# A hybrid decoder layer on eight cores: each head's output from past tokens by scores and values instead of a state

## Chip, cores and metric
One Trainium2 chip, all eight of its cores. Each core computes 64 of the 512 tokens; the time of a run is that of the slowest core, in microseconds (us). The median of three runs of the kernel before is 364.8 us (364.54 to 365.17).

## What is computed
A decoder layer of width 1024 in float32: a norm, eight projections, two token mixers side by side, gates and an output projection, then a gated feed-forward part with short causal convolutions. The change touches one of the mixers, hgrn2, for which the reference has chunks of 32 tokens with a state that is carried on:

```
f = lb + (1.0 - lb) * sigmoid(fz)          # decay of each key channel
k = (1.0 - lb) * sigmoid(-fz)
att = where(causal, q_t @ k_t, 0)           # inside a chunk, with decays
o_intra = att @ v
o = q_c @ s                                 # from all chunks before
s = s * d_c + kd_c @ v_c
```

There are 8 heads, each with 128 key and 128 value channels. The output of a token is the sum over all tokens up to it of (query, key with the decay between them) times the value.

## The kernel before, in words
**Tokens.** A core holds a window of T = 512 tokens that ends with its own 64 (OWN), preceded by zeros where the window begins ahead of the sequence. The 64 own tokens and 2 before them (HALO) are the M = 66 tokens whose outputs are needed; the PRE = 446 tokens before them only feed the mixers. In tiles of 128 tokens the past is three full tiles and a last one of LAST = 62 tokens. Feature-major tensors have 128 channels in the partitions and tokens along the free side.

**The loop over heads** (L1451, j = 0 to 7) sets the order on TensorE (PE). For each head it makes, from tile P_j (weights split in a high and a low part), the product FZ over all 512 tokens (`over_tokens(..., 0)`, L1356, L1357, L1360), then `gate(j - 1)` (L1406 to L1408) and `outputs(j - 1)`, then the product XA (`over_tokens(..., 1)`), the turn of the keys `keys_turned(j)` (L1416), the sum of squares `summed(j - 1)` (L1445), and then a filler out of SLOTS (L41): a projection for the own tokens, for which weights are streamed past 32-column tiles of the array. `own_rounds` (L1264) computes 64 tokens with 512 columns of weights moving, `halo_rounds` (L1274) the 2 halo tokens with 256. Heads 1, 2, 5 and 6 have one half of a projection as filler, heads 0 and 4 a whole one (`own_whole`), head 3 the second half of the values (`v_product`, L1248 to L1253), and head 7 none, but the first rounds of za in its place (L1481 to L1487). `attend(j)` stands between own rounds and halo rounds of the filler.

**A head's output.** `decays` on VectorE (DVE) scans the decays: `dec` for the past tokens, up to the first of the 66, and `pq`, `xx`, `rx` for the 66. GpSimd (POOL) makes the decayed keys in k_t (L567, `kd_ready`) and q_in, k_in and q_pre (L576 to L580, `in_ready`). PE turns the decayed keys to token-major (L1416); ScalarE (ACT) copies them to kd_tm (L772, `kt_read`). `attend` sums keys by values over the four tiles of tokens, in two halves of 64 key channels (L1429), to kv, the state ahead of the 66 tokens, and makes the scores of the 66 tokens among themselves (L1432). `state(j)` on DVE copies kv to s_0 (L1063, `s_ready`) and the masked scores to att (L1065). One head later `outputs` makes att by values (L1438) and s_0 by q_pre (L1439) into o_p, which ACT reads (L689, L693).

**Weights.** SyncE (SP) issues all transfers in one queue, in the order of LOAD; each tile of 1 MB waits until its slot of the ring is free (L467 to L480). The slot R_V lies over the values of heads 0 to 3 in v_tm and waits for `kv_done` (L473); its first tile is gB1a, with P7 behind it. Ahead of tile up2a, SP waits for `kv_done`, `v_moved` and `o_done` (L512 to L514) and loads x and gains again. P7's end (`tile_done`) frees the slots of six tiles.

**What waits for what around the change.** ACT's sigmoid that writes k_t of the next head waits for `kt_done` (L743), ACT's kd_tm copy for `kt_done` and `kv_done` (L769 to L771), with `o_log`, `root` and `xc_hi` behind it on ACT. DVE's `state(j)` is the last step of head j, ahead of `decays(j + 1)`. POOL's q_in waits for `att_done` and `o_done` (L574, L575).

Of the kernel before, what the change touches and what calls it, by code (L numbers as in the profile page):

```python
# [9 lines left out]
ACT = mybir.ActivationFunctionType  # L10

CORES = 8
P = 128
# [3 lines left out]
HEADS = KD  # L17
NT = T // P
# [8 lines left out]
M = OWN + HALO  # L27
PRE = T - M
MID = M // 2
LAST = PRE - (NT - 1) * P  # L30
# [122 lines left out]
def layer(nc, x, mask_in, wts, par, lru, gains, out):  # L153
    ctx = ExitStack()
    with ctx:
# [12 lines left out]
        def new(name, shape, dt=F32):  # L168
            t = at(name, shape, dt, top[0])
            top[0] += size(shape)  # L170
            return t
# [11 lines left out]
        def sem(name):  # L183
            return ctx.enter_context(nc.semaphore(name))
# [17 lines left out]
        ident = new("ident", [P, P])  # L202
# [38 lines left out]
        start, start_end = over(off_st)  # L241
# [17 lines left out]
        k_t = new("k_t", [P, T])  # L259
        f_t = new("f_t", [P, T])  # L260
        dec = f_t
        kd_tm = new("kd_tm", [P, NT, P])
        off_xc = top[0]
        xc = [new(f"xc{s}", [P, T]) for s in range(2)]
        xc_hi = new("xc_hi", [P, T], F32R)
# [4 lines left out]
        q_in = new("q_in", [P, M])  # L270
        k_in = new("k_in", [P, M])
        q_pre = new("q_pre", [P, M])
        s_0 = new("s_0", [P, P])
        att = new("att", [P, M])
        off_l = top[0]
        l_r = new("l_r", [P, T])
# [30 lines left out]
        B_FZ, B_XA, B_OWN, B_HALO, B_KT, B_S, B_R, B_I = range(8)  # L307
        B_TURN = [0, 4, 0, 4]
        B_GAIN = 6
        kv = bank[B_S][:, 0:P]  # L310
        att_p = bank[B_S][0:M, P:P + M]
        o_p = bank[B_S][:, 2 * P:2 * P + M]
        o_sum = bank[B_R][:, 0:M]
# [41 lines left out]
        rx_ready = sem("rx_ready")  # L355
        kd_ready = sem("kd_ready")
        in_ready = sem("in_ready")
        kt_done = sem("kt_done")
        kt_read = sem("kt_read")
        kv_done = sem("kv_done")  # L360
        s_ready = sem("s_ready")
        att_done = sem("att_done")
        att_ready = sem("att_ready")
        o_done = sem("o_done")
# [98 lines left out]
        @block.sync  # L463
        def _(sp):
            def tile(n):

                slot, m = RAW_SLOT[n], RAW_PRIOR[n]  # L467
                if m in SPLIT:
                    sp.wait_ge(lo_ready, n_split(m + 1))
                elif m >= 0:  # L470
                    sp.wait_ge(tile_done, m + 1)
                elif slot == R_V:
                    sp.wait_ge(kv_done, HEADS // 2)  # L473
                elif slot in (R_PART0, R_PART0_TOO):
                    sp.wait_ge(tile_done, TILE[f"P{HEADS - 2}"] + 1)
                elif slot in (R_PART1, R_PART1_TOO, R_H, R_H2, R_H3, R_H4):
                    sp.wait_ge(tile_done, LAST_P + 1)
                elif slot in (R_LRU, R_LRU_TOO):
                    sp.wait_ge(gates_done, 2 * HEADS)
                sp.dma_start(w_raw[slot][:, :], wts[n]).then_inc(w_landed[slot], 16)  # L480

            def window(t):
                sp.dma_start(x_in[:, t, :], x[P * t:P * t + P, :]).then_inc(x_landed[t], 16)

            window(0)
            sp.dma_start(g_row[:, :], gains[G_PRE:G_PRE + 1, :]).then_inc(g_pre_landed, 16)
            tile(LOAD[0])
            window(1)
            tile(LOAD[1])
            window(2)  # L490
            window(3)
            sp.dma_start(pv[:, :], par).then_inc(par_landed, 16)
            tile(LOAD[2])
            tile(LOAD[3])
            sp.dma_start(lru_w[:, :, :, :].rearrange("p a b c -> p (a b c)"), lru).then_inc(lru_landed, 16)
            sp.dma_start(valid[:, :], mask_in.to_broadcast([P, T])).then_inc(mask_landed, 16)

            def by_halves(dst, src, done):
                for c in range(2):
                    sp.dma_start(dst[OWN * c:OWN * c + OWN, own_of], src(OWN, HALF * c, HALF)).then_inc(done, 16)  # L500

            def by_quarters(dst, src, done):
                for q in range(4):
                    sp.dma_start(dst[Q * q:Q * q + Q, :], src(Q, QUART * q, QUART)).then_inc(done, 16)

            def gain(g):
                return lambda n, c, w: gains[g:g + 1, c:c + w].to_broadcast([n, w])

            for n in LOAD[4:]:
                if n == TILE["up2a"]:  # L510

                    sp.wait_ge(kv_done, HEADS)  # L512
                    sp.wait_ge(v_moved, 32)
                    sp.wait_ge(o_done, HEADS)  # L514
                    by_halves(x_own, lambda n, c, w: x[PRE + HALO:T, c:c + w], x_again)
                    by_quarters(x_halo, lambda n, c, w: x[PRE:PRE + Q, c:c + w], x_again)
                    for g, t in ((G_POST, g_post), (G_PREF, g_pref)):
                        by_halves(t, gain(g), g_late_landed)
                        by_quarters(t[:, halo_of], gain(g), g_late_landed)
                if n == TILE["up6a"]:  # L520

                    by_halves(g_postf, gain(G_POSTF), g_postf_landed)
                tile(n)
            sp.wait_ge(x2_ready, 1)
            for b in range(2):
                sp.dma_start(out[:, HALF * b:HALF * b + HALF], x_own[OWN * b:OWN * b + OWN, :]).then_inc(stored, 16)
            sp.wait_ge(stored, 2 * 16)
# [57 lines left out]
        def _(act):  # L585
# [139 lines left out]
            for j in range(HEADS):  # L725
# [14 lines left out]
                act.wait_ge(fz_done, j + 1)  # L740
                if j:
                    act.wait_ge(in_ready, 5 * j)
                    act.wait_ge(kt_done, j)  # L743
                A(k_t[:, :], bank[B_FZ][:, :], ACT.Sigmoid, scale=-1.0).then_inc(sg_ready, 1)  # L744
                if j == 0:
                    evacuate_turned("q", q_fm)
# [19 lines left out]

                if j == 3:
                    split_hi(TILE["v1b"])
                act.wait_ge(kt_done, j + 1)  # L769
                if j:  # L770
                    act.wait_ge(kv_done, j)  # L771
                A(kd_tm[:, :, :].rearrange("p a b -> p (a b)"), bank[B_KT][:, :], ACT.Copy).then_inc(kt_read, 1)  # L772
                if j:
                    o_log(j - 1)
                    root(j - 1)
# [95 lines left out]
        def _(dve):  # L871
# [184 lines left out]

            def state(j):

                dve.wait_ge(kv_done, j + 1)
                dve.wait_ge(att_done, j + 1)  # L1060
                if j:
                    dve.wait_ge(o_done, j)
                V.tensor_copy(s_0[:, :], kv).then_inc(s_ready, 1)  # L1063
                dve.wait_ge(consts_made, ALL_CONSTS)
                V.copy_predicated(out=att[0:M, :], mask=amask[0:M, :].bitcast(U32), data=att_p).then_inc(att_ready, 1)  # L1065

# [42 lines left out]
            yb_make(1)  # L1109

            dve.wait_ge(in_ready, 5 * HEADS)
            dve.wait_ge(kt_done, HEADS)
            dve.wait_ge(own_read, READ["gB~"])
            dve.wait_ge(za_own, 1)
            V.tensor_tensor(mix_t[:, own_of], bank[2][:, :], sig_a[:, own_of], ALU.mult).then_inc(za_gated, 1)
# [94 lines left out]
        def _(pe):  # L1210
# [196 lines left out]
                    MM(bank[b][:, :], hi, xc_lo[:, :], start=False, stop=False)  # L1407
                    MM(bank[b][:, :], lo, xc_hi[:, :], start=False, stop=True).then_inc(gates_done, 1)  # L1408

            def keys_turned(j):  # L1410
                pe.wait_ge(kd_ready, j + 1)
                if j:
                    pe.wait_ge(kt_read, j)
                for t in range(NT):
                    n = P if t < NT - 1 else LAST
                    ins = nc.tensor.transpose(bank[B_KT][0:n, P * t:P * t + P], k_t[:, P * t:P * t + n], ident[:, :])  # L1416
                ins.then_inc(kt_done, 1)

            def attend(j):

                pe.wait_ge(kt_read, j + 1)
                if j:
                    pe.wait_ge(o_read, j)
                    pe.wait_ge(s_ready, j)
                    pe.wait_ge(att_ready, j)
                for t in range(NT):
                    n = P if t < NT - 1 else LAST
                    for rows in (slice(0, P // 2), slice(P // 2, P)):
                        ins = MM(kv[rows, :], kd_tm[0:n, t, rows], v_tm[0:n, j, t, :], start=t == 0, stop=t == NT - 1)  # L1429
                ins.then_inc(kv_done, 1)  # L1430
                pe.wait_ge(in_ready, 5 * j + 5)
                MM(att_p, k_in[:, :], q_in[:, :], start=True, stop=True).then_inc(att_done, 1)  # L1432

            def outputs(j):
                pe.wait_ge(att_ready, j + 1)
                pe.wait_ge(s_ready, j + 1)
                pe.wait_ge(v_moved, 16 if j < HEADS // 2 else 32)
                MM(o_p, v_own[0:M, P * j:P * j + P], att[0:M, :], start=True, stop=False)  # L1438
                MM(o_p, s_0[:, :], q_pre[:, :], start=False, stop=True).then_inc(o_done, 1)  # L1439

            def summed(j):

# [8 lines left out]
            for j in range(HEADS):  # L1451
# [7 lines left out]
                    outputs(j - 1)  # L1459
                    pe.wait_ge(conv_step, LRU_TAPS * j)  # L1460
                over_tokens(bank[B_XA][:, :], j, 1).then_inc(tile_done, 1)
                keys_turned(j)
                if j:
                    summed(j - 1)
                if len(SLOTS[j]) == 2:
                    w = SLOTS[j][0][:-1]
                    own_whole(w, PRIOR[w], between=lambda: attend(j))
                    continue
                for i, f in enumerate(SLOTS[j]):
                    if f == "v1":  # L1470
                        v_product(1, ("ogT0", "ogT1"), after=lambda: attend(j))
                    else:
                        own_product(f[:-1], f[-1], PRIOR[f[:-1]], between=None if i else lambda: attend(j))

            j = HEADS - 1
            zaa, zab, zba, zbb = (tiles_of(w, h) for w in ("za", "zb") for h in "ab")
# [27 lines left out]
            halo_rounds(zbb, yb, KT, zb_halo, False, False, range(KT - 1))  # L1504

            pe.wait_ge(mix_made, 1)
            pe.wait_ge(kt_read, HEADS)
            pe.wait_ge(o_read, HEADS)
            turn_own((4, 5), mix_t).then_inc(mix_turned, 1)
            halo_rounds(zbb, yb, KT, zb_halo, False, True, [KT - 1]).then_inc(tile_done, 2)  # L1510
# [192 lines left out]
```

## Time and profile before
| | |
|---|---|
| median of 3 runs | 364.8 us |
| the profiled execution | 364.55 us |
| its span on the slowest core (core 6) | 362.8 us |
| spans of the eight cores | 361.1 to 362.8 us |
| busy: PE, DVE, ACT, POOL | 352.9, 177.1, 148.4, 43.5 us |
| DMA traffic | 86.72 MB, mean 239 GB/s |

The span is the time from the first to the last instruction of one execution; the time of that execution has 1.75 us more around it. Busy time of an engine that another one waits for says more than its share: PE's products are pipelined, so one product's duration is longer than the time until the next one starts. The chain in order of time gives the latter.

### The profile page before, as it was taken

The page shows a single profiled execution, that of the slowest core. Times are in us where ns is not written, and L with a number is a line of the kernel's source. Part 1 is how long each engine was busy: PE and PEld are TensorE (multiplying, and loading weights), DVE is VectorE, ACT ScalarE, POOL GpSimd, SP SyncE. Part 2 cuts the span into 40 slices and gives each one's busy share as a digit, 9 for nine tenths or more (in the row PEclk, how much of TensorE's full clock was granted, in tenths as well). Part 3 has the DMA queues.
Part 4 walks back from the last instruction along what each step waited for, and adds up shares of the span by engine and source line. Part 5 has one row for each costly group of instructions (what it writes and reads, how often), then busy time and mean ns, then how long its engine had stood idle before and what let it go on. Part 6 is the DMA issues. An engine that isn't in the chain of part 4 may idle for free.

```text
span 362.8 us, 7012 instructions; the slowest of 8 cores (361.1 to 362.8 us)
## 1 busy us (share of the span) xinstructions
PE 352.9 (97%) x2917; PEld 212.4 (59%) x2917; DVE 177.1 (49%) x372; ACT 148.4 (41%) x256; POOL 43.5 (12%) x79
## 2 busy tenths in 40 slices
PE   6899999999999999999999999999999999999993
PEld 3778467377585787886485776854434444346331
DVE  1775725306958476047528377464532255333701
ACT  3563521037474671276265573646001432223211
POOL 1001003006041140005004050301000000000000
PEclk9999999999999999999999999999999999999997
DMA  7999869468363605042395727979999999999991
GB/s 205 327 304 288 316 240 314 153 201 264 139 211 116 233 15 217 2 121 126 118 300 181 248 85 231 342 244 315 286 351 349 320 375 338 310 338 323 339 343 34
DMA packets 14056, 86.72 MB, mean 239 GB/s; under 512 B 1719, under 2 KB 2759, under 8 KB 4040
## 3 DMA queue, kind: packets, MB, share of 16 engines
q1 hardware_dynamic: 13474, 86.00, 70.9%
q8 instruction: 23, 0.38, 0.4%
q10 hardware_dynamic: 550, 0.27, 0.3%
q14 instruction: 9, 0.07, 0.1%
HBM read 85.73 MB, written 0.26 MB: 237 GB/s over the span
## 4 chain that ended last, share of the span: by engine, by line
PE 93%; DMA 4%; ACT 1%; DVE 1%; SPq 0%; issue 0%; ACTq 0%
PE bank L1264 25%; PE bank L1274 13%; PE bank L1356 9%; PE bank L1360 8%; PE bank L1357 8%; PE bank L1618 5%; PE bank L1253 4%; DMA w_raw<-weights_dram 4%; PE bank L1248 4%; PE bank L1249 4%; PE bank L1429 3%; PE bank L1406 1%; PE bank L1368 1%; PE bank L1408 1%; PE bank L1407 1%; PE bank L1600 1%
## 5 line engine op out<-in xcount | busy, mean ns | idle before, releaser
L1356 PE MATMUL bank<-h_hi,w_hi 128*128 128x512 f32 x128 | 52.0, 406 | 0.0
L1357 PE MATMUL bank<-h_lo,w_hi 128*128 128x512 f32 x128 | 50.4, 394 | 0.0
L1264 PE MATMUL bank<-w_raw,g_f 128*32 128x512 f32 x320 | 36.3, 594 | 0.0
L1264 PE MATMUL bank<-w_raw,h_own 128*32 128x512 f32 x320 | 36.2, 595 | 0.0
L876 DVE TENSOR_TENSOR w_lo<-w_raw,w_hi 128x2048 fp32r<-128x2048 f32 x12 | 27.4, 2286 | 14.6 <-ACT w_hi L594 14.6
L1360 PE MATMUL bank<-h_hi,w_lo 128*128 128x512 f32 x128 | 32.3, 395 | 0.0
L1356 PEld LDWEIGHTS bank<-h_hi,w_hi 128*128 128x128 f32 x128 | 24.1, 188 | 8.0 <-issue 2.9
L981 DVE TENSOR_SCALAR f_t<-k_t,hc 128x512 f32<-128x512 f32 x8 | 3.9, 487 | 50.5 <-ACT k_t L744 50.5
L567 POOL TENSOR_TENSOR k_t<-k_t,f_t 128x445 f32<-128x445 f32 x8 | 8.3, 1040 | 161.9 <-DVE f_t L986 161.9
L1360 PEld LDWEIGHTS bank<-h_hi,w_lo 128*128 128x128 f32 x128 | 24.1, 188 | 5.7
L1248 PE MATMUL bank<-w_hi,h_hi 128*128 128x512 f32 x64 | 26.4, 412 | 1.0 <-ACT w_hi L594 1.0
L1357 PEld LDWEIGHTS bank<-h_lo,w_hi 128*128 128x128 f32 x128 | 24.1, 188 | 4.9
L1249 PE MATMUL bank<-w_hi,h_lo 128*128 128x512 f32 x64 | 25.7, 401 | 0.0
L1006 DVE SCALAR_TENSOR_TENSOR xc<-bank,pv,xc 128x512 f32<-128x512 f32 (+3 forms) x32 | 23.9, 747 | 3.0 <-PE bank L1360 2.1
L594 ACT ACTIVATE w_hi<-w_raw 128x2048 fp32r<-128x2048 f32 x11 | 21.1, 1916 | 9.6 <-DMA w_raw<-weights_dram 5.0
L1173 DVE TENSOR_SCALAR u_c<-bank,pv 128x64 f32<-128x64 f32 x22 | 6.5, 338 | 33.0 <-ACT u_c L842 33.0
L1264 PEld LDWEIGHTS bank<-w_raw,h_own 128*32 128x32 f32 x320 | 9.5, 109 | 19.6 <-issue 19.1
L1264 PEld LDWEIGHTS bank<-w_raw,g_f 128*32 128x32 f32 x320 | 9.8, 110 | 18.8 <-issue 17.9
L1618 PE MATMUL bank<-w_raw,yf 128*64 128x512 f32 x88 | 19.4, 596 | 0.0
L1274 PE MATMUL bank<-w_raw,h_own 128*32 128x256 f32 x320 | 18.6, 380 | 0.0
L1274 PE MATMUL bank<-w_raw,g_f 128*32 128x256 f32 x320 | 18.2, 379 | 0.0
L1182 DVE SCALAR_TENSOR_TENSOR u_c<-bank,pv,u_c 128x64 f32<-128x64 f32 x88 | 17.8, 275 | 0.0
(222 smaller groups left out, 534.5 us busy)
## 6 DMA issues: line engine op xcount, KB each, us to landing
w_raw<-weights_dram SPq DMA_DIRECT2D x77, 1024.0 KB, 15.0
x_in<-x_dram SPq DMA_DIRECT2D x4, 512.0 KB, 11.9
lru_w<-lru_w_dram SPq DMA_DIRECT2D x1, 1024.0 KB, 21.2
v_own<-v_tm ACTq DMA_DIRECT2D x2, 132.0 KB
valid<-there_dram SPq DMA_DIRECT2D x1, 256.0 KB, 23.4
x_own<-x_dram SPq DMA_DIRECT2D x2, 128.0 KB, 14.3
g_post<-gains_dram SPq DMA_DIRECT2D x2, 128.0 KB, 12.5
g_pref<-gains_dram SPq DMA_DIRECT2D x2, 128.0 KB, 10.7
```

What stands on the lines that cost most here:

```text
L594: A(w_hi[PART_SLOT[n]][:, :], w_raw[RAW_SLOT[n]][:, :], ACT.Copy).then_inc(hi_ready, 1)
L876: V.tensor_tensor(w_lo[PART_SLOT[n]][:, :], w_raw[RAW_SLOT[n]][:, :], w_hi[PART_SLOT[n]][:, :].bitcast(F32), ALU.subtract).then_inc(lo_rea ...
L1006: V.scalar_tensor_tensor(out=xc[j % 2][:, step:T], in0=bank[B_XA][:, 0:T - step], scalar=pcol(j, LRU_TAPS - 1 - step), in1=xc[j % 2][:, st ...
L1182: V.scalar_tensor_tensor(out=uc[:, v, :], in0=src[:, t:t + OWN], scalar=col(pv, O_FFN + FPB * (4 * g + v) + t), in1=uc[:, v, :], op0=ALU.m ...
L1248: MM(psum, xh, part_of(w_hi, n, k), start=first, stop=False)
L1249: return MM(psum, xl, part_of(w_hi, n, k), start=False, stop=False)
L1264: ins = MM(acc[Q * q:Q * q + Q, :], x[:, k0 + k, t:t + Q], w_raw[RAW_SLOT[tiles[q // 2]]][:, HALF * k:HALF * k + HALF], start=first and k ...
L1274: ins = MM(acc[Q * q:Q * q + Q, :], x[:, k0 + k, 0:Q], w_raw[RAW_SLOT[tiles[q // 2]]][:, c:c + QUART], start=first and k == 0, stop=last a ...
L1356: MM(psum, part_of(w_hi, k), h_hi[:, k, :], start=k == 0, stop=False)
L1357: MM(psum, part_of(w_hi, k), h_lo[:, k, :], start=False, stop=False)
L1360: ins = MM(psum, part_of(w_lo, k), h_hi[:, k, :], start=False, stop=k == KD - 1)
L1618: ins = MM(bank[2][OWN * b:OWN * b + OWN, :], yf[:, kb, :], w_raw[RAW_SLOT[n]][:, HALF * (2 * b + k):HALF * (2 * b + k) + HALF], start=kb ...
```

## The change
The past tokens no longer pass through a state. The decayed keys (feature-major, as POOL leaves them) are multiplied by the decayed queries q_pre, tile by tile of tokens: four products of 128 tokens by 66 queries, side by side in one bank (pre_p). DVE copies the 4 x 66 columns to a_pre, and `outputs` multiplies v_tm by a_pre over the four tiles, in the same sum as att by values. The turn of the keys, its copy on ACT, the product of keys and values, and s_0 go. `attend(j)` stands behind the filler's halo rounds in all heads but 3 and 7, where its place stays. The semaphores kt_done, kt_read, kv_done and s_ready go; pre_ready is new; waits for the others are placed as the diff shows.

```diff
-        kd_tm = new("kd_tm", [P, NT, P])
+        a_pre = new("a_pre", [P, NT, M])
...
-        kv = bank[B_S][:, 0:P]
+        pre_p = bank[B_KT][:, 0:NT * M]
...
                 elif slot == R_V:
-                    sp.wait_ge(kv_done, HEADS // 2)
+                    sp.wait_ge(o_done, HEADS // 2)
...
-                    sp.wait_ge(kv_done, HEADS)
                     sp.wait_ge(v_moved, 32)
                     sp.wait_ge(o_done, HEADS)
...
                 if j:
                     act.wait_ge(in_ready, 5 * j)
-                    act.wait_ge(kt_done, j)
+                    act.wait_ge(att_done, j)
                 A(k_t[:, :], bank[B_FZ][:, :], ACT.Sigmoid, scale=-1.0).then_inc(sg_ready, 1)
...
-                act.wait_ge(kt_done, j + 1)
-                if j:
-                    act.wait_ge(kv_done, j)
-                A(kd_tm[:, :, :].rearrange("p a b -> p (a b)"), bank[B_KT][:, :], ACT.Copy).then_inc(kt_read, 1)
...
             def state(j):
 
-                dve.wait_ge(kv_done, j + 1)
                 dve.wait_ge(att_done, j + 1)
                 if j:
                     dve.wait_ge(o_done, j)
-                V.tensor_copy(s_0[:, :], kv).then_inc(s_ready, 1)
+                V.tensor_copy(a_pre[:, :, :].rearrange("p t m -> p (t m)"), pre_p).then_inc(pre_ready, 1)
...
-            def keys_turned(j):
+            def attend(j):
+
                 pe.wait_ge(kd_ready, j + 1)
-                if j:
-                    pe.wait_ge(kt_read, j)
+                pe.wait_ge(in_ready, 5 * j + 5)
+                if j:
+                    pe.wait_ge(o_read, j)
+                    pe.wait_ge(pre_ready, j)
+                    pe.wait_ge(att_ready, j)
+                for t in range(NT):
+                    MM(pre_p[:, M * t:M * t + M], k_t[:, P * t:P * t + P], q_pre[:, :], start=True, stop=True)
+                MM(att_p, k_in[:, :], q_in[:, :], start=True, stop=True).then_inc(att_done, 1)
+
+            def outputs(j):
+                pe.wait_ge(att_ready, j + 1)
+                pe.wait_ge(pre_ready, j + 1)
+                pe.wait_ge(v_moved, 16 if j < HEADS // 2 else 32)
+                MM(o_p, v_own[0:M, P * j:P * j + P], att[0:M, :], start=True, stop=False)
                 for t in range(NT):
                     n = P if t < NT - 1 else LAST
-                    ins = nc.tensor.transpose(bank[B_KT][0:n, P * t:P * t + P], k_t[:, P * t:P * t + n], ident[:, :])
-                ins.then_inc(kt_done, 1)
...
-                for t in range(NT):
-                    n = P if t < NT - 1 else LAST
-                    for rows in (slice(0, P // 2), slice(P // 2, P)):
-                        ins = MM(kv[rows, :], kd_tm[0:n, t, rows], v_tm[0:n, j, t, :], start=t == 0, stop=t == NT - 1)
-                ins.then_inc(kv_done, 1)
...
-                MM(o_p, s_0[:, :], q_pre[:, :], start=False, stop=True).then_inc(o_done, 1)
+                    ins = MM(o_p, v_tm[0:n, j, t, :], a_pre[0:n, t, :], start=False, stop=t == NT - 1)
+                ins.then_inc(o_done, 1)
...
                 over_tokens(bank[B_XA][:, :], j, 1).then_inc(tile_done, 1)
-                keys_turned(j)
                 if j:
                     summed(j - 1)
                 if len(SLOTS[j]) == 2:
                     w = SLOTS[j][0][:-1]
-                    own_whole(w, PRIOR[w], between=lambda: attend(j))
+                    own_whole(w, PRIOR[w])
+                    attend(j)
                     continue
...
-                        own_product(f[:-1], f[-1], PRIOR[f[:-1]], between=None if i else lambda: attend(j))
+                        own_product(f[:-1], f[-1], PRIOR[f[:-1]])
+                        attend(j)
...
-            pe.wait_ge(kt_read, HEADS)
+            pe.wait_ge(pre_ready, HEADS)
```

## Rows read from the trace of the kernel before

**Rows 1.** The page, busy time, share and instructions of each engine
```profile
PE 352.9 (97%) x2917; PEld 212.4 (59%) x2917; DVE 177.1 (49%) x372; ACT 148.4 (41%) x256; POOL 43.5 (12%) x79
```

**Rows 2.** Waits between 60 and 235 us: in total, times, longest
```profile
PEld bank L1264 <- issue: 14.6, 49, 0.3
```

**Rows 3.** Busy by stretch: engines (x), then granted clock, DMA share, GB/s
```profile
100.00:235.00 135.00, 135.00 (x880) 96.61 (x879) 76.29 (x120) 71.72 (x106) 29.18 (x47) 1.00 0.48 168
...
262.00:356.00 94.00, 93.98 (x1081) 39.39 (x1075) 34.06 (x139) 23.45 (x65) 0.00 (x0) 1.00 0.98 331
```

**Rows 4.** Timeline of weight loads at the end: start, length, idle before
```profile
354.07 0.14 PEld L1618 LDWEIGHTS bank<-w_raw,yf 128*64 128x64 f32 x2 [0.29 <-issue]
354.98 0.20 PEld L1618 LDWEIGHTS bank<-w_raw,yf 128*64 128x64 f32 x4 [0.77 <-DMA w_raw<-weights_dram]
```

**Rows 5.** SP's issues of weight tiles from 150, 165 and 225 us on
```profile
L480 SPq DMA_DIRECT2D w_raw<-weights_dram x2: 327/387/447, 157.2 to 157.6; - x2
...
L480 SPq DMA_DIRECT2D w_raw<-weights_dram x5: 327/328/1143, 171.1 to 181.7; - x5
...
L480 SPq DMA_DIRECT2D w_raw<-weights_dram x6: 327/483/2016, 235.9 to 239.8; - x6
```

**Rows 6.** Chain in order of time, heads 1 and 2: start, us, what
```profile
103.85 0.22 PE bank L1439 x2
104.07 0.29 PE bank L1356
104.36 0.23 PE bank L1357
...
113.88 1.17 PE bank L1429 x16
115.06 0.26 PE bank L1432 x2
115.32 1.86 PE bank L1274 x32
117.18 0.43 PE bank L1356
```

**Rows 7.** The same chain in head 7
```profile
235.84 0.44 PE bank L1416 x4
...
244.92 0.17 PE bank L1438 x2
...
248.89 1.73 PE bank L1274 x32
```

**Rows 8.** The same chain, single pieces of the whole span
```profile
123.49 0.42 PE bank L1406
...
144.42 0.29 PE bank L1248
...
195.09 3.57 PE bank L1264 x32
...
298.32 3.43 PE bank L1264 x32
```

**Rows 9.** Groups by form: busy us, mean ns | idle before, releaser
```profile
L1438 PEld LDWEIGHTS bank<-att,v_own 66*128 66x128 f32 x16 | 3.0, 190 | 0.7
...
L1439 PEld LDWEIGHTS bank<-q_pre,s 128*128 128x128 f32 x16 | 2.4, 191 | 0.0
...
L1432 PEld LDWEIGHTS bank<-q_in,k_in 128*66 128x66 f32 x16 | 1.6, 136 | 1.4 <-issue 1.4
L1429 PEld LDWEIGHTS bank<-v_tm,kd_tm 62*64 62x64 f32 x32 | 1.6, 131 | 1.4 <-issue 1.4
...
L1416 PEld LDWEIGHTS bank<-ident,k_t 128*62 128x62 f32 x8 | 0.9, 109 | 0.0
...
L957 DVE COPY h_own<-bank 128x264 f32<-128x264 f32 x2 | 0.8, 424 | 0.0
```

**Rows 10.** Timeline of DVE in head 7
```profile
242.41 0.28 DVE L1063 COPY s<-bank 128x128 f32<-128x128 f32 x1
```

More of the change, by code:

```diff
@@ L272, in layer @@
         q_pre = new("q_pre", [P, M])
-        s_0 = new("s_0", [P, P])
         att = new("att", [P, M])
@@ L357, in layer @@
         in_ready = sem("in_ready")
[L358 to L361, printed above, removed]
+        pre_ready = sem("pre_ready")
         att_done = sem("att_done")
@@ L1111, in _ @@
             dve.wait_ge(in_ready, 5 * HEADS)
-            dve.wait_ge(kt_done, HEADS)
+            dve.wait_ge(o_done, HEADS)
             dve.wait_ge(own_read, READ["gB~"])
@@ L1408, in gate @@
                     MM(bank[b][:, :], lo, xc_hi[:, :], start=False, stop=True).then_inc(gates_done, 1)
-            def keys_turned(j):
+            def attend(j):
                 pe.wait_ge(kd_ready, j + 1)
-                if j:
-                    pe.wait_ge(kt_read, j)
-                for t in range(NT):
-                    n = P if t < NT - 1 else LAST
-                    ins = nc.tensor.transpose(bank[B_KT][0:n, P * t:P * t + P], k_t[:, P * t:P * t + n], ident[:, :])
-                ins.then_inc(kt_done, 1)
-            def attend(j):
-                pe.wait_ge(kt_read, j + 1)
+                pe.wait_ge(in_ready, 5 * j + 5)
                 if j:
                     pe.wait_ge(o_read, j)
-                    pe.wait_ge(s_ready, j)
+                    pe.wait_ge(pre_ready, j)
                     pe.wait_ge(att_ready, j)
                 for t in range(NT):
-                    n = P if t < NT - 1 else LAST
-                    for rows in (slice(0, P // 2), slice(P // 2, P)):
-                        ins = MM(kv[rows, :], kd_tm[0:n, t, rows], v_tm[0:n, j, t, :], start=t == 0, stop=t == NT - 1)
-                ins.then_inc(kv_done, 1)
-                pe.wait_ge(in_ready, 5 * j + 5)
+                    MM(pre_p[:, M * t:M * t + M], k_t[:, P * t:P * t + P], q_pre[:, :], start=True, stop=True)
                 MM(att_p, k_in[:, :], q_in[:, :], start=True, stop=True).then_inc(att_done, 1)
@@ L1435, in outputs @@
                 pe.wait_ge(att_ready, j + 1)
-                pe.wait_ge(s_ready, j + 1)
+                pe.wait_ge(pre_ready, j + 1)
                 pe.wait_ge(v_moved, 16 if j < HEADS // 2 else 32)
                 MM(o_p, v_own[0:M, P * j:P * j + P], att[0:M, :], start=True, stop=False)
-                MM(o_p, s_0[:, :], q_pre[:, :], start=False, stop=True).then_inc(o_done, 1)
+                for t in range(NT):
+                    n = P if t < NT - 1 else LAST
+                    ins = MM(o_p, v_tm[0:n, j, t, :], a_pre[0:n, t, :], start=False, stop=t == NT - 1)
+                ins.then_inc(o_done, 1)
             def summed(j):
@@ L1466, in _ @@
                     w = SLOTS[j][0][:-1]
-                    own_whole(w, PRIOR[w], between=lambda: attend(j))
+                    own_whole(w, PRIOR[w])
+                    attend(j)
                     continue
-                for i, f in enumerate(SLOTS[j]):
+                for f in SLOTS[j]:
                     if f == "v1":
```

## The prediction

> **What bounds the kernel now.** I read the page first: PE is busy for 97% of the span [rows 1]. Then the waits by engine between 60 and 235 us, the stretch of the eight heads. The long ones there are those of POOL, DVE and ACT for PE or for each other. PE's own largest entry is the "issue" time of the weight loads of L1264, which lies beside products that are still streaming [rows 2]. The granted clock is 1.00, the upper level of 2.4 GHz, from 100 us to the end [rows 3]. So the time of the heads is the length of PE's own stream of instructions, and I price the change in pieces of the chain in order of time, where each piece is the time until PE takes the next one. Last I looked at the end of the kernel, where weights arrive. The DMA engines are at a share of 0.98 there [rows 3], and the last tile makes a weight load of L1618 idle 0.77 us at 354.98 where its neighbours idle 0.29 [rows 4]. There two bounds end within half a microsecond of each other: PE's stream, and a stream of transfers that begins when P7 is finished (SP's six issues from 235.9 us [rows 5]).
>
> **Three prices for a small product.** An f32 product here is two records, each with a weight load. In the chain L1438 takes 0.17 [rows 7], L1439 0.22, and the L1356 behind them 0.29 instead of the usual 0.23 [rows 6]: 0.45 for four records, 0.11 each. The four turns of L1416, of one record each, take 0.44 [rows 7], again 0.11 a record, though they stream 128 columns and not 66. What is paid is the load of 128 weight columns. I take **0.22 for each 66-column product** with such weights. The second price is a **switch of the shape of the tile** in the array. L1264 is 3.57 after another shape and 3.43 after L1274 [rows 8]; L1274 is 1.86 after L1432 [rows 6] and 1.73 after L1264 [rows 7]: 0.14 each. L1356 is 0.43 after the 32-column tiles and 0.23 in a run of its own kind: 0.20 [rows 6]. The third is a switch of rows alone. The loads of L1429 go from 128*64 to 62*64 with an idle of 1.4 us in eight heads, 0.17 each, and the load of L1432 behind them idles 0.17 again. The turn with 128*62 weights idles not at all, and L1438 with 66 rows 0.09, which is in its 0.17 [rows 9]. Where 64-row turns come before L1406, that takes 0.42 and not 0.24 [rows 8]. So a stationary operand of 62 rows costs a switch in and a switch out, and one of 66 rows does not.
>
> **The change, part by part.**
> *Turns and keys-values product go, key-query products come (attend).* Take head 2 as the pattern of the six heads with an own filler (0, 1, 2, 4, 5, 6). Before: L1416 0.44, L1429 1.17, L1432 0.26, halo rounds 1.86, the first L1356 0.43, in all 4.16 [rows 6, 7]. After, the halo rounds follow the own rounds directly: 1.73. Then one switch, 0.20, four products at 0.22, 0.88, the 66*66 product without its switch, 0.26 - 0.14 = 0.12, and the next L1356 at 0.29: 3.22, which is 0.94 less. (Heads 0 and 4 have four tiles and save their 0.14 in the second own rounds.) Head 3 has attend inside the v product, before and after, among 128-column products: 0.44 + 1.17 + 0.26 + 0.29 [rows 8] = 2.16 becomes 0.88 + 0.12 + 0.29 = 1.29, 0.87 less. Head 7 keeps attend between own and halo rounds: 0.44 + 1.17 + 0.26 + 1.86 = 3.73 becomes 0.20 + 0.88 + 0.12 + 1.86 = 3.06, 0.67 less.
> *The output gets five products instead of two.* Before: 0.17 + 0.22 and L1356 at 0.29, 0.68. After: 0.17, three at 0.22, and the fourth, whose stationary v_tm has 62 rows, 0.17 for the switch and 0.22; then L1356 at 0.43, because the shape switches back. That is 0.17 + 0.66 + 0.39 + 0.43 = 1.65, 0.97 more. In head 7 the next piece is L1264, which pays its switch anyway: 0.83 more.
> The trace has no product of 62 rows with 128 weight columns, so its two switches (0.17, and 0.43 - 0.29 = 0.14) are bounded: from nothing, as at the 128*62 turn, to the same with a whole weight load laid open as well, 0.19 (L1439's) [rows 9]. I take 0.17 and 0.14, since L1429's last products differ from those before them in rows alone, which is just this switch. The Trainium skill speaks against the change here ("TensorEngine Tiling (Array Packing)", Tiling Modes, Key Properties): a product over at most 64 rows can be a row-tiled mode, and a change of mode drains the engine. By that rule the 62-row product drains it twice and the sum below stands; without it the sum is rival A's. The idle of 0.17 in the trace agrees.
> *Sum on PE.* Six heads at -0.94 + 0.97 = +0.03, head 3 at +0.10, head 7 at +0.16: **+0.44 us**. The 0.9 us a head that attend gives up come back behind the next FZ product.
> *Copies.* ACT's kd_tm copy goes. ACT waits for PE's turns ahead of it today and will wait for o_summed, which PE gives in the same place: nothing. DVE copies 128x264, 0.42 as L957 [rows 9], instead of 128x128, 0.28 [rows 10]. In head 7, the tightest, DVE comes to this copy at 242.41 [rows 10] and PE to the outputs at 244.92 [rows 7]. After, PE is there 0.67 sooner, at 244.25 on the same scale; DVE is done at 242.41 + 0.42 + 0.22 (its masked copy) = 243.05. In the other heads a whole FZ product of 24 records at 0.23 lies between. Behind this step on DVE is the next head's decay work, which waits for that FZ anyway, so the later attend costs nothing. ACT's sigmoid into k_t now waits for att_done, which PE gives before it begins that FZ. POOL's products into q_in wait for o_done, up to 0.8 later; DVE's scans, which they need too, take longer than that. They end long before the filler does, which is where attend wants them.
> *SP's queue.* The slot over v_tm (tile gB1a) waits for o_done of head 3 instead of its keys-values product: its issue moves from 157.6 [rows 5] to about 163. Behind it stands P7, today issued at 171.1 [rows 5] when DVE has split P5, so it does not move; gB1a is wanted at 195.09 [rows 8], 32 us after its new issue. Nothing. The late x and gain transfers waited for o_done of head 7 already; counted from P7's end it comes 0.16 later, with six tiles queued ahead.
> *The tail.* P7's end moves by heads 0 to 6, 0.18 + 0.10 = +0.28, and with it the transfers. PE arrives 0.44 later at a load that idled 0.48 too long, so the transfer still ends last: **+0.3 us**. The profiled execution took 364.55 (span 362.8 and 1.75 around it) and would take 364.85. It stands 0.25 under the median of the runs, so I forecast 364.8 + 0.3 = **365.1**. A measurement of this kernel can tell about 0.2%, 0.73 us, from no change.
>
> **Rivals.**
> *A, no switch (faster).* If 62 rows with 128 columns pass as 66 rows do, seven heads lose 0.31 from my sum and head 7 0.17: 0.44 - 2.34 = -1.9. P7's end moves by 0.28 - 2.17 = -1.9, so the transfers follow: 362.9. For it: the 128*62 turns don't idle. Against: L1429. A relative is cheaper records: should they stream at 0.08 each and not 0.11, the ten records a head that are net new (sixteen for six) give back 0.3 a head, 2.4 in all. The rows show 0.11 in every run of such loads, so I give it little. The Trainium skill ("TensorE: Matmul & The Clock Gate", Back-to-back issue gap) has about 81 ns a matmul for 128 columns in a stream with loads; by its figure, an estimate, the time would be 362.8.
> *B, dearer switches (slower).* The switch into 62 rows cannot hide behind streaming columns, since the product before it has 66 of them, where the others have 128 to 512. If the whole load of 0.19 is laid open beside the 0.17, eight heads pay 1.5 more and the transfers start 1.3 later: 366.5. It decides once the 62-row pair takes over 0.48 in the chain and not 0.39 (eight times 0.09 is 0.7 us).
> *C, a late copy (slower).* DVE's longer copy, or attend behind the halo rounds, makes the outputs wait. Against it stands the 1.2 us of head 7, and more elsewhere. At 0.3 to 0.5 a head it would give 2 to 4 us: 368.
>
> **Chances.** Forecast 0.58, A with its relative 0.22, B 0.13, C or another wait 0.07. An error of 0.1 a head carries the forecast over either bound, so of its 0.58 about 0.03 fall to the faster side and 0.05 to the slower: faster 0.25, within 0.2% 0.50, slower 0.25. The range runs from a little below A to B, 362.5 to 366.5; it leaves out C and the outer parts of A and B.
>
> **What would show it.** In the chain after: halo rounds at 1.73 in heads 1, 2, 5 and 6; four key-query products at 1.08 with their switch; the L1356 behind the outputs at 0.43 and an idle of about 0.17 before the loads of 62*128 (A if neither is there, B if the pair takes over 0.48). P7's last product ends within 0.5 us of 235.84. PE shows no wait for DVE's copy, else C. The tail is read wrongly if the last weight load no longer waits for its transfer, or waits over a microsecond.

## The result, and the profile after

The changed kernel takes 364.09 us (median of 16 runs) beside 364.77 us for the kernel before in the same comparison: a ratio of 0.998 with a 95% interval of 0.9971 to 0.999, so 0.7 us less (0.4 to 1.1). The forecast was 0.3 us more. The size lies inside its range, but the sign is wrong.

The profiled execution has a span of 362.5 us. On its page, the busy times and the chain that ended last, by engine:

```profile
PE 353.0 (97%) x2869; PEld 215.9 (60%) x2869; DVE 178.4 (49%) x372; ACT 144.7 (40%) x248; POOL 43.3 (12%) x79
...
PE 83%; DMA 13%; ACT 1%; DVE 1%; SPq 1%; issue 0%; ACTq 0%
```

PE is as busy as before [rows 1]. The same line of the chain in the profile before:

```profile
PE 93%; DMA 4%; ACT 1%; DVE 1%; SPq 0%; issue 0%; ACTq 0%
```

The slowest core of the profile after waited for weights at the end. That is no mark of the change, as core 2 of the profile before has a DMA share of 13% too.

The chain in order of time, heads 1 and 2 (start, us, what). L1416 and L1419 are the output's products, L1346 is the first record of the next product, L1426 is the sum of squares, L1254 and L1264 are the own and halo rounds, L1409 the four key-query products and L1410 the scores of the 66:

```profile
101.52 0.17 PE bank L1416 x2
101.69 1.03 PE bank L1419 x8
102.72 0.43 PE bank L1346
...
108.50 0.17 PE bank L1426 x2
108.67 3.57 PE bank L1254 x32
112.24 1.73 PE bank L1264 x32
113.96 1.04 PE bank L1409 x8
115.00 0.12 PE bank L1410 x2
115.12 0.28 PE bank L1346
```

Set beside [rows 6, 7]: the turn (0.44) is gone, the halo rounds are 1.73 for 1.86, and 1.04 + 0.12 + 0.28 stand for 1.17 + 0.26 + 0.43. The output's later products are 1.03 for 0.22, and the L1346 behind them is 0.43 for 0.29. The same in head 3, inside the v product:

```profile
141.25 0.84 PE bank L1409 x8
142.09 0.12 PE bank L1410 x2
142.21 0.28 PE bank L1238
```

and in head 7, where attend still stands between own and halo rounds:

```profile
234.44 0.17 PE bank L1426 x2
...
238.18 1.04 PE bank L1409 x8
239.21 0.12 PE bank L1410 x2
239.33 1.86 PE bank L1264 x32
...
242.96 1.03 PE bank L1419 x8
```

The groups by form (busy us, mean ns | idle before) show the loads of these products and DVE's copy:

```profile
L1409 PEld LDWEIGHTS bank<-q_pre,k_t 128*128 128x128 f32 x64 | 7.8, 191 | 3.4 <-issue 3.3
...
L1419 PEld LDWEIGHTS bank<-a_pre,v_tm 128*128 128x128 f32 x48 | 6.0, 192 | 0.0
...
L1053 DVE COPY a_pre<-bank 128x264 f32<-128x264 f32 x8 | 3.4, 427 | 11.8 <-PE bank L1410 11.8
...
L1419 PEld LDWEIGHTS bank<-a_pre,v_tm 62*128 62x128 f32 x16 | 2.4, 184 | 0.5
```

The loads of the 62*128 rows idle 0.5 us in eight heads, 0.06 each, and not the 0.17 that L1429 had [rows 9]; yet the chain pays for them, as experiment 3 shows. PE has no wait for DVE's copy. DVE's timeline in head 7:

```profile
241.01 0.42 DVE L1053 COPY a_pre<-bank 128x264 f32<-128x264 f32 x1
241.35 0.22 DVE L1055 COPY_PREDICATED att<-amask,bank 66x66 f32<-66x66 uint32 x1
```

It is done at 241.57, and the outputs begin at 242.79: 1.2 us of margin, as worked out ahead. The timeline of weight loads at the end, on this core:

```profile
352.31 0.20 PEld L1600 LDWEIGHTS bank<-w_raw,yf 128*64 128x64 f32 x4 [1.15 <-DMA w_raw<-weights_dram]
...
354.77 0.20 PEld L1600 LDWEIGHTS bank<-w_raw,yf 128*64 128x64 f32 x4 [1.40 <-DMA w_raw<-weights_dram]
```

The last two tiles came late, and the loads idled 0.86 and 1.11 us more than the usual 0.29. Their cost is less than this sum: from P7's end to the last down product this core took 122.27 us, 1.24 more than the cores that lost nothing.

**One measure for all kernels.** Cores start the heads at different times, 48.8 to 50.5 us after their first instruction in the profile before, since the first weights land differently. I therefore take from PE's timeline on each core the stretch from the first record of the first FZ to the end of P7's last record ("heads"), and from there to the end of the last down product ("tail"). The first is the same on all cores of a profile within 0.07 us. The second has a least value, when no transfer is late, and more on other cores. Each ratio compares with executions of the kernel before on the same occasion (medians of 364.8 to 366.9 us). Executions in which one die ran at a lower granted clock are left out of all times; in the first runs of experiments 0 to 3 every execution was such a one, so only the four cores at full clock are read from those profiles, and each kernel was run again.

| kernel | heads, us | least tail, us | ratio of times, 95% interval |
|---|---|---|---|
| before | 185.40 | 120.95 | 1 |
| changed | 185.09 | 121.03 | 0.998 (0.9971 to 0.999) |
| before, attend moved | 183.77 | 120.95 | 0.9949 (0.993 to 0.9967) |
| changed, attend not moved | 186.75 | 121.02 | 1.0025 (1.0011 to 1.0039) |
| changed, 128 rows in the last product | 183.18 | 120.88 | 0.9928 (0.9912 to 0.9943) |
| before, attend moved, 128 rows | 182.69 | 120.80 | 0.9916 (0.9901 to 0.9931) |

PE's whole difference between the two kernels of the study is -0.31 + 0.08 = -0.23 us.

### The profile page after: what moved, and what is told of

It is laid out like the page before. It is cut to its first block, busy times and chain, and to the rows that moved or that the text cites. A ratio compares the mean times of both kernels' runs of the same rounds, so it can differ in the third digit from the quotient of the medians.

```text
span 362.5 us, 6894 instructions; the slowest of 8 cores (360.8 to 362.5 us)
## 1 busy us (share of the span) xinstructions
PE 353.0 (97%) x2869; PEld 215.9 (60%) x2869; DVE 178.4 (49%) x372; ACT 144.7 (40%) x248; POOL 43.3 (12%) x79
## 4 chain that ended last, share of the span: by engine, by line
PE 83%; DMA 13%; ACT 1%; DVE 1%; SPq 1%; issue 0%; ACTq 0%
PE bank L1254 23%; DMA w_raw<-weights_dram 13%; PE bank L1264 12%; PE bank L1346 9%; PE bank L1350 8%; PE bank L1347 8%; PE bank L1243 4%; PE bank L1238 4%; PE bank L1239 4%; PE bank L1419 2%; PE bank L1409 2%; PE bank L1396 1%; PE bank L1398 1%; PE bank L1397 1%; PE bank L1358 1%; DVE w_lo L867 1%
## 5 line engine op out<-in xcount | busy, mean ns | idle before, releaser
L1346 PE MATMUL bank<-h_hi,w_hi 128*128 128x512 f32 x128 | 52.0, 407 | 0.0
L1254 PE MATMUL bank<-w_raw,g_f 128*32 128x512 f32 x320 | 36.3, 594 | 0.0
L1254 PE MATMUL bank<-w_raw,h_own 128*32 128x512 f32 x320 | 35.8, 594 | 0.0
L1346 PEld LDWEIGHTS bank<-h_hi,w_hi 128*128 128x128 f32 x128 | 24.1, 188 | 6.1 <-issue 0.4
L1254 PEld LDWEIGHTS bank<-w_raw,h_own 128*32 128x32 f32 x320 | 9.7, 110 | 20.8 <-issue 20.5
L1254 PEld LDWEIGHTS bank<-w_raw,g_f 128*32 128x32 f32 x320 | 9.8, 110 | 18.8 <-issue 17.9
L1264 PE MATMUL bank<-w_raw,h_own 128*32 128x256 f32 x320 | 18.5, 379 | 0.0
L1264 PE MATMUL bank<-w_raw,g_f 128*32 128x256 f32 x320 | 18.2, 379 | 0.0
L773 ACT ACTIVATE xc_hi<-xc 128x512 fp32r<-128x512 f32 x8 | 5.0, 631 | 32.7 <-DVE xc L997 32.7
```

The source lines that it names most:

```text
L1254: ins = MM(acc[Q * q:Q * q + Q, :], x[:, k0 + k, t:t + Q], w_raw[RAW_SLOT[tiles[q // 2]]][:, HALF * k:HALF * k + HALF], start=first and k ...
L1264: ins = MM(acc[Q * q:Q * q + Q, :], x[:, k0 + k, 0:Q], w_raw[RAW_SLOT[tiles[q // 2]]][:, c:c + QUART], start=first and k == 0, stop=last a ...
L1346: MM(psum, part_of(w_hi, k), h_hi[:, k, :], start=k == 0, stop=False)
```

## The experiments

In the expectations, T is the theory that the time follows PE's pieces (and the transfers that start at P7's end), and R a rival to it.

**0. The changed kernel again**, with no edit.

> The changed kernel as it is, for an interval beside the others. Theory T (the time follows PE's pieces and, at the end, the transfers that start with P7's end): the profile of the change had P7's end 0.31 us after-the-first-FZ earlier than before (185.09 for 185.40 on every core) and 0.09 us more behind it, so the time is 0.2 to 0.3 us less than before. Rival R (something besides PE's order of pieces gains, such as ACT without its copy or a transfer issued at another time): 0.7 us less or more than that.

On the four cores that are read the heads took 185.09 us.

> The changed kernel again, on another occasion, for an undisturbed time on all eight cores. The four cores of the undisturbed die had P7's end 185.09 us after the first FZ, as in the first profile. T: 0.2 to 0.3 us less than before. R: 0.7 us less or more.

The heads: 185.09 again, on eight cores. The time: 0.9988 (0.9974 to 1.0003), 0.4 us less, with the forecast of T and that of R both inside the interval.

**1. Only the move**, in the kernel before:

```diff
-                    own_whole(w, PRIOR[w], between=lambda: attend(j))
+                    own_whole(w, PRIOR[w])
+                    attend(j)
...
-                        own_product(f[:-1], f[-1], PRIOR[f[:-1]], between=None if i else lambda: attend(j))
+                        own_product(f[:-1], f[-1], PRIOR[f[:-1]])
+                        attend(j)
```

> The kernel before with nothing but attend moved behind the filler's halo rounds in heads 0, 1, 2, 4, 5, 6; state, turns and copies stay. T: each of the six heads loses one switch into the halo rounds (1.86 becomes 1.73) and one part of the switch into the next FZ (0.43 becomes 0.29), 0.27 a head, so P7's end and the time are 1.6 us less than before, and less than in the changed kernel. R: no gain here, since the gain is not in PE's order.

Heads of 183.75 to 183.80 on the four cores that are read: 1.6 less.

> The kernel before with only attend moved, again for its time. On the undisturbed die its P7's end came at 183.77 after the first FZ, 1.63 less than before. T: 1.4 to 1.7 us less than before on all eight cores. R: as before.

0.9949, 1.9 us less (1.2 to 2.6). The chain in head 2 of this kernel:

```profile
112.94 1.73 PE bank L1274 x32
114.67 1.17 PE bank L1429 x16
115.84 0.26 PE bank L1432 x2
116.10 0.29 PE bank L1356
```

L1429 and L1432 cost what they did [rows 6], and 0.13 and 0.14 are gone around them. The move alone makes the state version faster than the changed kernel, which had 0.9988 (0.9974 to 1.0003) on the same occasion.

**2. Only the scores**, attend back in its old place (the lines of experiment 1 reversed, in the changed kernel).

> The changed kernel with attend back between own rounds and halo rounds. T: 0.28 us a head comes back in six heads, so P7's end is 1.4 us later than in the kernel before, and the time 1.3 to 1.5 us more. R: as fast as the changed kernel.

Heads of 186.75 to 186.76: 1.35 more than before. Its chain in head 2, from the second profile:

```profile
113.16 1.04 PE bank L1409 x8
114.20 0.12 PE bank L1410 x2
114.32 1.86 PE bank L1264 x32
116.18 0.43 PE bank L1346
```

1.04 + 0.12 + 1.86 + 0.43 = 3.45, against 3.17 in the changed kernel.

> The changed kernel with attend back between own and halo rounds, again for its time on all eight cores. On the undisturbed die P7's end was at 186.75 after the first FZ, 1.35 later than before. T: 1.2 to 1.5 us more than before. If what the changed kernel gains beyond PE's pieces comes with the scores (and not with the early end of the halo rounds, which frees ring slots 1.4 us earlier in a head), this version has it too and is at most 1.0 us slower than before.

Heads of 186.75 on eight cores; the time is 1.0025 (1.0011 to 1.0039), 0.9 us more (0.4 to 1.4). The sign is as expected; the size of T, 1.2 to 1.5, and the rival's, up to 1.0, both lie in the interval.

**3. All 128 rows in the output's last product**, in the changed kernel. a_pre holds zeros behind its 62 rows, set once at the start (not shown: the counts of pre_ready are doubled where it is waited for, since DVE now gives it twice a head):

```diff
+            G.memset(a_pre[:, NT - 1, :], 0.0).then_inc(consts_made, 1)
...
-                V.tensor_copy(a_pre[:, :, :].rearrange("p t m -> p (t m)"), pre_p).then_inc(pre_ready, 1)
+                past = NT - 1
+                V.tensor_copy(a_pre[:, 0:past, :].rearrange("p t m -> p (t m)"), pre_p[:, 0:past * M]).then_inc(pre_ready, 1)
+                V.tensor_copy(a_pre[0:LAST, past, :], pre_p[0:LAST, past * M:NT * M]).then_inc(pre_ready, 1)
...
-                    n = P if t < NT - 1 else LAST
-                    ins = MM(o_p, v_tm[0:n, j, t, :], a_pre[0:n, t, :], start=False, stop=t == NT - 1)
+                    ins = MM(o_p, v_tm[:, j, t, :], a_pre[:, t, :], start=False, stop=t == NT - 1)
```

> The changed kernel, but the last product of the output takes all 128 rows of v_tm, with zeros in the rows of a_pre behind the 62 (set once); DVE copies in two pieces for it, about 0.2 us more a head. T with switches of rows: the pair of the 62 rows loses 0.15 and the L1346 behind it goes from 0.43 to 0.28, 0.30 a head; P7's end is 2.4 us earlier than in the kernel before and the time 2.4 us less. Rival without switches (62 rows cost what 128 do, and the 0.43 has another cause): the time stays at that of the changed kernel, and 0.43 stays.

Heads of 183.18, 1.91 less than in the changed kernel. The chain, outputs of head 1 (L1421 is the former L1419, L1349 the former L1346):

```profile
101.76 0.17 PE bank L1419 x2
101.93 0.89 PE bank L1421 x8
102.83 0.28 PE bank L1349
```

0.89 for 1.03, and 0.28 for 0.43: a product over 62 rows cost 0.14 more than one over 128, and 0.15 more in the piece behind it. That is the switch in and out, priced ahead at 0.17 and 0.14.

> The changed kernel with all 128 rows in the last product, again for its time. On the undisturbed die P7's end was at 183.18, 2.22 less than before, and the stretch behind it 0.07 shorter on PE. T: 2.0 to 2.4 us less than before; 1.9 less than the changed kernel. If the transfers of the tail do not follow P7's end, less than half of that.

0.9928, 2.6 us less (2.1 to 3.2).

**4. Only SP's wait**, in the kernel before:

```diff
-                    sp.wait_ge(kv_done, HEADS // 2)
+                    sp.wait_ge(o_done, HEADS // 2)
```

> The kernel before with one edit: SP's wait for the slot over v_tm is for o_done of head 3 and not for its keys-values product, as in the change. T: gB1a is issued at about 163 and not at 157.6, P7 still at 171, P7's end stays at 185.4 after the first FZ, and the time is the same within 0.2%. R (the later issue is what gained the rest in the changed kernel): 0.3 us or more less than before.

0.9998 (0.9986 to 1.0009); heads 185.38 to 185.41. SP's issues of weight tiles between 150 and 168 us, the second of them gB1a (on core 5, whose first FZ began at 51.5 us, 1.0 later than on the core of [rows 5]):

```profile
L480 SPq DMA_DIRECT2D w_raw<-weights_dram x2: 328/328/328, 158.2 to 164.1; - x2
```

gB1a went out about 5.5 us later than before, counted from the first FZ. That costs and gains nothing that shows.

**5. The state version with both lessons**: attend moved, and all 128 rows in the keys-values product, with zeros in kd_tm behind the 62 (not shown: attend's new place as in experiment 1, and the doubled counts of kt_read).

```diff
+            G.memset(kd_tm[:, NT - 1, :], 0.0).then_inc(consts_made, 1)
...
-                A(kd_tm[:, :, :].rearrange("p a b -> p (a b)"), bank[B_KT][:, :], ACT.Copy).then_inc(kt_read, 1)
+                past = NT - 1
+                A(kd_tm[:, 0:past, :].rearrange("p a b -> p (a b)"), bank[B_KT][:, 0:past * P], ACT.Copy).then_inc(kt_read, 1)
+                A(kd_tm[0:LAST, past, :], bank[B_KT][0:LAST, past * P:NT * P], ACT.Copy).then_inc(kt_read, 1)
...
-                    n = P if t < NT - 1 else LAST
...
-                        ins = MM(kv[rows, :], kd_tm[0:n, t, rows], v_tm[0:n, j, t, :], start=t == 0, stop=t == NT - 1)
+                        ins = MM(kv[rows, :], kd_tm[:, t, rows], v_tm[:, j, t, :], start=t == 0, stop=t == NT - 1)
```

> The state version (kernel before) with attend moved and with all 128 rows in the last pair of the keys-values product, with zeros in the rows of kd_tm behind the 62 (set once); ACT copies in two pieces. T: the load's idle of 0.17 before the 62*64 rows goes in each head, so P7's end is at 182.6 after the first FZ (1.2 less than with the move alone) and the time 2.6 to 2.8 us less than before, less than in any version with scores. Rival: the copy in two pieces on ACT delays attend and gives it back; then an idle before L1429 shows in the chain. For the versions with scores being the better base it would have to come out above 183.2.

Heads of 182.65 to 182.72, 1.08 less than with the move alone, and 0.9916, 3.1 us less (2.5 to 3.6). It has the shortest stream on PE of the study; its time is not clear of experiment 3's, since the two intervals overlap. Its chain in head 2, L1431 being the former L1429:

```profile
114.18 1.02 PE bank L1431 x16
115.20 0.26 PE bank L1434 x2
115.46 0.29 PE bank L1359
```

L1431 is 1.02 for 1.17, and nothing stands ahead of it: ACT's two copies are not waited for. The second switch, into L1434, stays: it takes 0.26 behind the 64-column halves, where the same product behind 128-column ones took 0.12 in the changed kernel.

**6. The end without its last transfer.** Both kernels without the load of tile down10 and without the wait for it:

```diff
+                if n == TILE["down10"]:
+                    return
...
-                raw_landed(n)
+                if g < N_UPG - 1:
+                    raw_landed(n)
```

> The kernel before without the transfer of the last weight tile, down10: its products use what its slot holds, so the output is not the layer's. If the tail waits for transfers on the slower cores, no core waits for a transfer in the last microseconds, the stretch from P7's end to the last down product is 120.9 us on every core, and the time is 0.5 to 1.2 us less than before. If transfers don't count there, the time stays.

The time fell as expected, 0.9977 (0.9963 to 0.999), 0.8 us. That no core would wait was a miss: only two of eight did not, and on the slowest (core 3) the two tiles before the last came late instead. Its timeline of weight loads:

```profile
353.08 0.20 PEld L1621 LDWEIGHTS bank<-w_raw,yf 128*64 128x64 f32 x4 [2.82 <-DMA w_raw<-weights_dram]
...
355.54 0.20 PEld L1621 LDWEIGHTS bank<-w_raw,yf 128*64 128x64 f32 x4 [1.40 <-DMA w_raw<-weights_dram]
```

The two late tiles are 2.46 us apart, where PE uses a tile in 1.72 when nothing is late (four pairs of loads, 0.43 apart). In these microseconds the transfers are all but done. The stretches of this core, with the DMA share and GB/s at the end of a line:

```profile
350.00:351.00 1.00, 1.00 (x6) 0.14 (x2) 0.00 (x0) 0.00 (x0) 0.00 (x0) 1.00 0.88 344
352.00:353.00 1.00, 0.00 (x0) 0.00 (x0) 0.00 (x0) 0.00 (x0) 0.00 (x0) 1.00 0.14 57
354.00:355.00 1.00, 1.00 (x6) 0.14 (x2) 0.00 (x0) 0.00 (x0) 0.00 (x0) 1.00 0.06 25
```

A share of 0.14 is about two of the 16 DMA engines, 0.06 is one. So PE does not wait for the stream as a whole, but for the few engines that are behind the others with their parts of the last tiles. The trace's packets give the pace: 8 KB in 0.31 us on an engine, and its sixteenth of a tile, eight packets, in 2.46. The slowest core of the changed kernel's profile ends alike, with shares of 0.17 and 0.04 in its last two microseconds of transfers.

> The changed kernel, also without the transfer of down10 (same part of the output left wrong). With the tail free of transfers T expects PE's difference alone: 121.04 from P7's end on every core, 0.22 us less in all than in the kernel before without down10. R: 0.5 us or more less than that one.

0.995 (0.9937 to 0.9963) of the kernel before with all tiles. Both ratios have the same executions of the kernel before below the line, so the two kernels are better compared with each other: means of 365.89 us (12 executions) and 364.82 (5), 1.07 apart, with an interval of about 0.5 to 1.6 that I work out from their scatter. That excludes T's 0.22 and is on the side of R. The tails were 121.03 to 122.18 on its cores, not 121.04 on every one, beside 120.95 to 123.85 without the change.

## Why the prediction was wrong

**The step that failed is the sum on PE**, +0.44 us, where PE's stream came out at -0.23, and with it the sign. Its mechanism held: turns and keys-values product go, the move spares a switch at the halo rounds and a part of the next, and five products with a 62-row one at the end bring nearly all of it back. What was off were its terms, each by a few hundredths, with the same sign in eight heads. The four key-query products took 1.04 with their switch and not 1.08. The output's four took 1.03 and not 1.05. The L1346 behind attend took 0.28 and not 0.29. Attend in six heads thus gave up 4.16 - 3.17 = 0.99 a head for 0.94, and the output, in heads 0 to 6, took 1.03 + 0.17 + 0.43 - 0.68 = 0.95 for 0.97. A head is at -0.04 where +0.03 was forecast, head 3 at -0.92 + 0.95 = +0.03 for +0.10, head 7 at -0.71 + 0.81 = +0.10 for +0.16. In sum -0.24 + 0.03 + 0.10 = -0.11 by rounded pieces; the timeline, which does not round them, has -0.23. The largest of the errors is the key-query product at 0.22: its records were taken as 0.11 each, and eight of them are 0.84 in head 3, 0.105 each. That makes 0.04 a head, 0.32 of the 0.55 between the two sums. The output came out 0.02 less, 0.16 in all: its records are at 0.11 (0.89 for eight in experiment 3), but the switch into the 62 rows was 0.14 for 0.17. The rest, 0.07, is the L1346 behind attend.

**Two effects of 1.3 to 1.7 us were subtracted.** The four kernels with state or scores, moved or not, separate them: the scores cost 1.35 us in the heads with attend in its old place (186.75 less 185.40) and 1.32 with it moved (185.09 less 183.77); the move gains 1.63 with the state and 1.66 with scores. The change is the sum of an edit that loses and one that gains. The forecast added them into one sum near nothing. Its chances, 0.50 for within 0.2% and 0.25 for each side, say as much: it hardly told its +0.3 from a fall. That the measured size lies inside the range says nothing for the sum.

**The switch around 62 rows (rival A against the forecast)** was near in size: 0.14 and 0.15 for 0.17 and 0.14. What should have shown it did not. I expected an idle of about 0.17 before the loads, as before L1429, and the profile shows 0.06. The reading that an idle must show was the wrong test; the chain's piece and experiment 3 are the right one. The Trainium skill's rule that a change of tiling mode drains the engine ("TensorEngine Tiling (Array Packing)", Tiling Modes) agrees with that experiment: with 128 rows both costs go. That the 62 rows ran in another mode is not itself shown. Rival B, a whole load laid open, is out: four products took 1.03 together. The relative of A, 0.08 a record, is out too: these f32 records are at 0.105 to 0.11. The Trainium skill's 81 ns a matmul ("TensorE: Matmul & The Clock Gate", Back-to-back issue gap) is not reached here.

**Copies and waits (rival C)**: nothing was late, and DVE's margin in head 7 was the 1.2 us that was worked out. **SP's queue**: nothing, by experiment 4.

**The tail**: P7's end was forecast 0.28 later and came 0.31 earlier in the heads' measure; that the transfers then set the end is borne out for the slower cores (experiment 6), while in every profile but that of experiment 4 some cores lose nothing. So the two bounds that "end within half a microsecond of each other" were too simple. The 0.77 before the last load [rows 4] was read as 0.48 lost; on that core the tail was 121.07, 0.12 over the least. It was the slowest because it began its heads last, at 50.5 us. The last load of the profile after waits 1.40, which is the sign that the prediction named for a tail read wrongly. What transfers cost at the end is 0 to 3 us by core and run, and the slowest core is often the one with late tiles.

**What stays open.** PE's stream explains 0.23 us of the fall. The time fell 0.7 (0.4 to 1.1) in the first comparison, which leaves 0.23 outside, and 0.4 (0.1 more to 1.0 less) in the second. The spans of all cores in the executions of the experiments say where the rest lies (us, against the kernel before on the same occasion; spans are means over the executions):

| kernel | heads and least tail | shortest core | slowest core |
|---|---|---|---|
| changed, again | -0.23 | -0.33 | -0.43 |
| before, attend moved | -1.63 | -1.65 | -1.78 |
| changed, attend not moved | +1.42 | +1.33 | +0.82 |
| changed, 128 rows | -2.29 | -2.44 | -2.54 |
| before, moved, 128 rows | -2.86 | -2.71 | -2.98 |
| changed, both without down10 | -0.23 | -0.22 | -1.10 |

The shortest core follows PE's stream within 0.15. What the time has beyond that stream is on the slower cores, which start late or wait for tiles at the end. Why they lose less with the scores or the move is open. SP's last issue before P7's end may have a part in it: it comes 12.8 us ahead of that end in the kernel before, 14.1 with attend moved, 13.7 with the scores alone and 14.7 in the changed kernel, the same on all eight cores of each profile, so the stream of the tail could start behind an emptier queue. That is argued only: the last tile landed 117.5 to 120.5 us after P7's end in the changed kernel's profile and 117.9 to 119.9 in the one before. SP's later wait is not the cause.

## What to carry to other kernels

When an edit consists of a part that loses and a part that gains, price and, if possible, run them apart: here the state version with attend moved (0.9949) beats the version that was made with it, and with full rows it has the lowest ratio (0.9916). Keep small products away from between two runs of the same tile shape, and give a product over 62 rows all 128 with zeros behind, which took 2.1 us off PE's stream here (1.91 in the heads and 0.15 behind them). Before a late load is priced, compare its core's tail with that of a core that waits for nothing: 0.48 of idle cost 0.12. Where a term comes back in every head, its second decimal decides the sign of the sum, so take it from a long run of such pieces and widen the chances when terms of 0.9 cancel to 0.03.

## What the runs showed of the hardware

An f32 product with 66 moving and 128 stationary columns costs 0.21 to 0.22 us in a run. The columns of its weights set this: the turns, with 128 moving columns, cost 0.11 a record as well, and the scores, with 66 moving and 66 stationary columns, take 0.12 for their two records. A stationary operand of 62 rows among ones of 128 rows costs 0.14 us going in and 0.15 coming out, and going in shows in no idle time of the load queue beyond 0.06. In the keys-values product, the same 62 rows cost 0.15 (1.17 to 1.02). At the end of a stream of 1 MB tiles, one to three of the 16 DMA engines finish last, and PE waits for them alone: the DMA share was down to 0.14 and 0.06 while loads idled 2.82 and 1.40 us, and the last two tiles landed 2.46 us apart, the time in which one engine moved its eight packets of 8 KB.
